# Second group's gathered rows in the activation buffers' upper halves, and the two later gathers beside the last expert of the group ahead

### What is the reference?

```python
def moe_ffn(h, router_w, router_bias, w_gate, w_up, w_down):
    ...
    _, gsel = lax.top_k(group_score, TOPK_GROUPS)          # 1 group of 4
    ...
    _, esel = lax.top_k(jnp.where(emask, score, NEG_INF_2), TOPK_EXPERTS)   # 2 experts in it
    ...
    y = jnp.zeros_like(t)
    for e in range(N_EXPERTS):                             # 16 experts, 2048 -> 512 -> 2048
        he = jax.nn.silu(t @ w_gate[e]) * (t @ w_up[e])
        y = y + combine[:, e:e + 1] * (he @ w_down[e])
    return y.reshape(b, s, d)
```

### What does the change do?

The second group's window (s = 1) goes to chunks 8 to 15 of the activation buffers `a_hi` and `a_lo`, which the s = 0 experts no longer need by then; the third's stays in `xw`. The drain stage is gone from the list: experts 7 and 11 have their down stage between the gate and the up stage of the next expert, like the others. The gather of the next group runs in four parts inside the gate stage of expert 7 (11), the down stage of expert 6 (10) and the up stage of expert 7 (11). `rows_hi` and `rows_lo` of the finished group move from the next expert's gate stage into the down stage itself, and the rounds of scatter and add stand one tile earlier.

```diff
--- before.py
+++ after.py
@@ -73,7 +73,7 @@
 
 EXPERTS = [x for j in range(4) for x in ((0, j), (3, j))] + [(s, j) for s in (1, 2) for j in range(4)]
 GATHERED_AS = {3: 1, 1: 2, 2: 3}
-DRAINED = {7: 1, 11: 2}
+FOLLOWED_BY = {7: 1, 11: 2}
 SCATTERED_IN = {8: 0, 12: 1}
 HT = 64
 
@@ -82,17 +82,12 @@
 
     out = [("gate", 0), ("up", 0)]
     for e in range(1, NE - 1):
-        out.append(("gate", e))
-        if e - 1 not in DRAINED:
-            out.append(("down", e - 1))
-        out.append(("up", e))
-        if e in DRAINED:
-            out.append(("drain", e))
+        out += [("gate", e), ("down", e - 1), ("up", e)]
     return out + [("gate", NE - 1), ("up", NE - 1), ("down", NE - 2), ("down", NE - 1)]
 
 
 STAGES = stages()
-STAGE_AT = {("down" if stage == "drain" else stage, e): BASE["moe"] + 4 * n for n, (stage, e) in enumerate(STAGES)}
+STAGE_AT = {(stage, e): BASE["moe"] + 4 * n for n, (stage, e) in enumerate(STAGES)}
 
 
 def gate_at(e):
@@ -392,6 +387,11 @@
         w_lo = sb("w_lo", [P, SPL, 2048], F32R)
         a_both = sb("a_both", [P, 2, DC, S], F32R)
         a_hi, a_lo = a_both[:, 0, :, :], a_both[:, 1, :, :]
+        xw2_hi, xw2_lo = (x[:, 8:16, :].rearrange("p c (h s) -> p (c h) s", h=2) for x in (a_hi, a_lo))
+
+        def window(s):
+            return (xw2_hi, xw2_lo) if s == 1 else (xw_hi, xw_lo)
+
         h_hi = sb("h_hi", [P, 4, S], F32R)
         h_lo = sb("h_lo", [P, 4, S], F32R)
         par = sb("par", [P, NPAR])
@@ -653,7 +653,7 @@
                     load_expert(gate_at(e), e, 0)
                 elif stage == "up":
                     load_expert(up_at(e), e, 1)
-                elif stage in ("down", "drain"):
+                else:
                     load_expert(down_at(e), e, 2)
             for p in range(8):
                 sp.wait_ge(W["final_ready"], p + 1)
@@ -1253,8 +1253,8 @@
                 n = P if s < 3 else HT
                 for b in part:
                     act.wait_ge(W["gathered"], 4 * GATHERED_AS[s] - 3 + b)
-                    src = psY[:, b, :] if s == 3 else psT[:, 0, 512 * (b % 2):512 * (b % 2) + 512]
-                    nc.scalar.activation(xw_hi[:, 4 * b:4 * b + 4, 0:n],
+                    src = psY[:, b, :] if s == 3 else psT[:, 0, 0:512]
+                    nc.scalar.activation(window(s)[0][:, 4 * b:4 * b + 4, 0:n],
                                          src.rearrange("p (c t) -> p c t", c=4)[:, :, 0:n],
                                          ACT.Copy).then_inc(W["window_hi"], 1)
 
@@ -1277,15 +1277,15 @@
             for stage, e in STAGES[:-1]:
                 s, j = EXPERTS[e]
                 if stage == "gate":
-                    before = EXPERTS[e - 1][0] if e and e - 1 not in DRAINED else None
+                    before = EXPERTS[e - 1][0] if e else None
                     for k in range(4):
                         if k == 0 and before == 3:
                             up_lower_rows(e - 1)
                         if before is not None and k == 2:
                             expert_hi(e - 1)
                         split(Tile(gate_at(e) + k + AHEAD))
-                        if e - 1 in DRAINED:
-                            rows_hi(e - 1, k)
+                        if k == 0 and e in FOLLOWED_BY:
+                            window_hi(FOLLOWED_BY[e], range(1))
                     expert_silu(e)
                 elif stage == "up":
                     for k in range(4):
@@ -1294,25 +1294,20 @@
                         if k == 2 and e == 2:
                             for n in range(4):
                                 group_sums(1, n)
-                        if k == 3 and e in DRAINED and s == 3:
-                            up_lower_rows(e)
                         split(Tile(up_at(e) + k + AHEAD))
-                elif stage == "down":
+                        if k == 1 and e in FOLLOWED_BY:
+                            window_hi(FOLLOWED_BY[e], range(3, 4))
+                else:
                     for k in range(4):
                         if k == 2 and e == NE - 2:
                             expert_hi(NE - 1)
                         split(Tile(down_at(e) + k + AHEAD))
                         if k == 1 and EXPERTS[e + 1][0] == 3:
                             folded_silu(e + 1)
-                else:
-                    into = DRAINED[e]
-                    window_hi(into, range(1))
-                    expert_hi(e)
-                    window_hi(into, range(1, 2))
-                    for k in range(4):
-                        split(Tile(down_at(e) + k + AHEAD))
-                        if k == 2:
-                            window_hi(into, range(2, 4))
+                        if k % 2 == 0 and e + 1 in FOLLOWED_BY:
+                            window_hi(FOLLOWED_BY[e + 1], range(1 + k // 2, 2 + k // 2))
+                        if e in FOLLOWED_BY:
+                            rows_hi(e, k)
             split(Tile(NT - 1))
             nc.scalar.activation(warm_root, zero, ACT.Sqrt)
 
@@ -2006,15 +2001,16 @@
                         last = nc.tensor.matmul(dst, xl, wh, start=False, stop=k == DC - 1)
                 last.then_inc(used, 1)
 
-            def window_part(t, part, j, half):
-
+            def window_part(t, part, s, j, half):
+
+                xh, xl = window(s)
                 dst = psT[:, part, 512 * half:512 * half + 512]
                 for i in range(4):
                     k = 4 * j + i
                     wh, wl = weights(t, 512 * i, 512)
-                    nc.tensor.matmul(dst, xw_hi[:, k, :], wh, start=k == 0, stop=False)
-                    nc.tensor.matmul(dst, xw_hi[:, k, :], wl, start=False, stop=False)
-                    last = nc.tensor.matmul(dst, xw_lo[:, k, :], wh, start=False, stop=k == DC - 1)
+                    nc.tensor.matmul(dst, xh[:, k, :], wh, start=k == 0, stop=False)
+                    nc.tensor.matmul(dst, xh[:, k, :], wl, start=False, stop=False)
+                    last = nc.tensor.matmul(dst, xl[:, k, :], wh, start=False, stop=k == DC - 1)
                 last.then_inc(used, 1)
 
             def stacked(dst, x, wh, wl, first, end):
@@ -2025,7 +2021,7 @@
                 nc.tensor.matmul(dst[0:HT], x[:, 0:HT], wl, start=False, stop=False)
                 return nc.tensor.matmul(dst, x, wh, start=False, stop=True)
 
-            def stacked_part(t, part, j, half):
+            def stacked_part(t, part, s, j, half):
 
                 dst = psT[:, part, 512 * half:512 * half + 512]
                 for i in range(4):
@@ -2050,7 +2046,7 @@
                 if part == 0:
                     g = 4 * GATHERED_AS[s]
                     pe.wait_ge(W["window_lo"], g)
-                (window_part if s < 3 else stacked_part)(t, part, k, j % 2)
+                (window_part if s < 3 else stacked_part)(t, part, s, k, j % 2)
 
             def turn(e):
 
@@ -2153,9 +2149,9 @@
                 if s == 3:
                     pe.wait_ge(W["perms_copied"], 1)
                 for b in part:
-                    dst = psY[:, b, :] if s == 3 else psT[:, 0, 512 * (b % 2):512 * (b % 2) + 512]
-                    if s < 3 and b > 1:
-                        pe.wait_ge(W["window_lo"], 4 * GATHERED_AS[s] - 5 + b)
+                    dst = psY[:, b, :] if s == 3 else psT[:, 0, 0:512]
+                    if s < 3 and b:
+                        pe.wait_ge(W["window_lo"], 4 * GATHERED_AS[s] - 4 + b)
                     for c in range(4):
                         for tt in range(2):
                             last = nc.tensor.matmul(dst[:, P * c:P * c + n],
@@ -2169,9 +2165,11 @@
                 if stage == "gate":
                     for k in range(4):
                         expert_part(e, 0, k)
-                        if k == 1 and e and e - 1 not in DRAINED:
+                        if k == 1 and e:
                             turn(e - 1)
-                        if k == 1 and e - 1 in SCATTERED_IN:
+                        if k == 0 and e in FOLLOWED_BY:
+                            gather(FOLLOWED_BY[e], range(1))
+                        if k == 0 and e - 1 in SCATTERED_IN:
                             scatter_round(SCATTERED_IN[e - 1], 1)
                 elif stage == "up":
                     for k in range(4):
@@ -2180,20 +2178,15 @@
                             gather(3, range(4))
                         if k == 0 and e in SCATTERED_IN:
                             scatter_round(SCATTERED_IN[e], 0)
-                elif stage == "down":
+                        if k == 1 and e in FOLLOWED_BY:
+                            gather(FOLLOWED_BY[e], range(3, 4))
+                else:
                     for n in range(4):
                         (window_down if s else big_down)(e, n)
                         if n == 1 and e == NE - 2:
                             turn(NE - 1)
-                else:
-                    pe.wait_ge(W["expert_silu"], e + 1)
-                    gather(DRAINED[e], range(1))
-                    turn(e)
```

(52 more changed lines are left out.)

### What did one profiled run look like?

The page is one execution under the profiler, slowest core; times in us unless marked ns, Lnnn a source line. Parts: engine busy times, 40 slices in busy tenths (PEclk is TensorE's granted clock), DMA queues, the critical chain, the costliest instruction groups (busy, mean ns, idle before and its releaser), DMA issues.

```text
span 2846.7 us, 44159 instructions
## 1 busy us (share of the span) xinstructions
PE 2792.0 (98%) x17174; PEld 2486.7 (87%) x17174; DVE 2205.7 (77%) x2765; ACT 1517.6 (53%) x1741; POOL 158.6 (6%) x227
## 2 busy tenths in 40 slices
PE   8999999999999999999999999999999999999998
PEld 8888888888888989999999989999898888788886
DVE  5775458999886899999999875555765777788887
ACT  5544564445555544444444454555544555566666
POOL 4000010100101000000000020111110000000000
PEclk9999999999999999999999999999999999999999
DMA  7574545555555588888788738444315777789895
GB/s 304 226 301 171 179 153 180 189 192 188 179 195 204 226 336 329 328 324 321 310 324 326 273 121 308 175 162 162 134 57 207 258 296 274 280 303 347 332 350 219
DMA packets 116251, 693.22 MB, mean 244 GB/s; under 512 B 14304, under 2 KB 27856, under 8 KB 35344
## 3 DMA queue, kind: packets, MB, share of 16 engines
q1 hardware_dynamic: 110384, 675.33, 63.1%
q10 hardware_dynamic: 4688, 11.01, 1.2%
q0 software_dynamic: 1040, 4.98, 0.5%
HBM read 680.79 MB, written 10.49 MB: 243 GB/s over the span
## 4 chain that ended last, share of the span: by engine, by line
PE 84%; DVE 8%; ACT 4%; issue 3%; DMA 2%; SPq 0%; DVEq 0%; ACTq 0%
PE psT L1393 12%; PE psT L1380 10%; PE psT L1367 6%; PE psT L1368 6%; PE psT L1369 6%; PE psT L1398 6%; PE psT L1381 5%; DVE w_lo L2227 4%; PE psT L1510 3%; ACT w_hi L672 2%; PE psT L2004 2%; PE psT L2006 2%; PE psT L2005 2%; PE psT L1512 1%; DMA raw<-tiles_dram 1%
## 5 line engine op out<-in xcount | busy, mean ns | idle before, releaser
L2227 DVE TENSOR_TENSOR w_lo<-raw,w_hi 128x2048 fp32r<-128x2048 f32 x531 | 1216.1, 2297 | 332.3 <-ACT w_hi L672 329.0
L672 ACT ACTIVATE w_hi<-raw 128x2048 fp32r<-128x2048 f32 x531 | 1011.3, 1910 | 367.9 <-PE psT L1369 124.5
L1380 PE MATMUL psT<-a_both,w_hi 128*128 128x512 f32 x1440 | 508.5, 398 | 3.4 <-issue 2.6
L1393 PE MATMUL psT<-a_both,w_hi 128*128 128x512 f32 x1504 | 472.8, 396 | 0.8 <-DVE pool L2563 0.8
L1381 PE MATMUL psT<-a_both,w_lo 128*128 128x256 f32 x1440 | 401.7, 279 | 0.0
L1398 PEld LDWEIGHTS psT<-a_both,w_lo 128*128 128x128 f32 x1504 | 282.5, 188 | 66.8
L1380 PEld LDWEIGHTS psT<-a_both,w_hi 128*128 128x128 f32 x1440 | 270.9, 188 | 67.2 <-issue 4.5
L1398 PE MATMUL psT<-a_both,w_lo 128*128 128x256 f32 x1504 | 295.4, 278 | 0.0
L1381 PEld LDWEIGHTS psT<-a_both,w_lo 128*128 128x128 f32 x1440 | 271.9, 189 | 0.3
L1367 PE MATMUL psT<-a_both,w_hi 128*128 128x256 f32 x784 | 228.8, 292 | 8.6 <-DVE pool L2388 3.2
L1393 PEld LDWEIGHTS psT<-a_both,w_hi 128*128 128x128 f32 x1504 | 229.1, 189 | 1.2 <-issue 1.1
(11 more groups left out here) (462 smaller groups left out, 5137.3 us busy)
## 6 DMA issues: line engine op xcount, KB each, us to landing
raw<-tiles_dram SPq DMA_DIRECT2D x531, 1024.0 KB, 5.1
pool<-ada_tiles_dram SPq DMA_DIRECT2D x96, 1024.0 KB, 4.9
bias_rows_dram<-pool ACTq DMA_DIRECT2D x1, 8192.0 KB, 56.1
pool<-bias_rows_dram SPq DMA_DIRECT2D x40, 128.0 KB, 4.4
raw<-tiles_dram SPq DMA_DIRECT2D x12, 256.0 KB, 8.1
pool<-bias_rows_dram SPq DMA_DIRECT2D x40, 64.0 KB, 4.6
pool<-mem_dram SPq DMA_DIRECT2D x4, 512.0 KB, 8.5
pool<-x_dram ACTq DMA_DIRECT2D x1, 2048.0 KB, 11.4
```

Of the source, the lines that this page charges most:

```text
L672: nc.scalar.activation(w_hi[:, t.k % SPL, :], raw[:, t.k % RAW, :], ACT.Copy).then_inc(hi_done, 1)
L1380: nc.tensor.matmul(dst.rearrange("p (h s) -> p h s", h=2), wh, a_both[:, :, a, :], start=first, stop=False)
L1393: nc.tensor.matmul(dst, w_hi[:, t.k % SPL, k * P:k * P + P], a_both[:, :, (k + at) % DC, :], start=k == 0, stop=False)
L2227: nc.vector.tensor_tensor(w_lo[:, t.k % SPL, :], raw[:, t.k % RAW, :], w_hi[:, t.k % SPL, :].bitcast(F32), ALU.subtract).then_inc(lo_done, 1)
```

### How fast was the old version?

| what | value |
| --- | --- |
| median of 3 runs | 2849.55 us (2848.0 to 2856.64) |
| the profiled execution, its time / its span | 2848.54 us / 2846.7 us |
| TensorE busy | 2792.0 us, 98% of the span |
| VectorE busy | 2205.7 us, 77% |
| ScalarE busy | 1517.6 us, 53% |
| chain that ended last | PE 84%, DVE 8%, ACT 4% |
| `w_lo` (L2227), one | 2297 ns, 531 times |
| `w_hi` (L672), one | 1910 ns, 531 times |

### Did it help?

Run time stayed within half a per cent, up by 0.39%.

The changed kernel takes 2861.7 us (median of 5 runs, 2857.8 to 2865.93) against 2851.56 us before (5 runs): ratio 1.0039, 95% interval 1.0024 to 1.0053. It is slower.

The account below looks back on a forecast made before the run. It took TensorE to bound the kernel around the change. Added waits of 13, 2.7 and 1.8 us (17.5), less idle gains of 4.4 and 3.4, made it about 10 us slower: 2859.5 us, range 2851 to 2867.

Parts of the forecast that it names:

- The ring: Down stage of expert 7: each round runs copy 1.92, remainder 2.28, add 0.68, upper half 0.61 in series, about 5.5 us.
- its whole wait of 13 us before the first scatter: First scatter round ready after 23.3 us; TensorE has four stacked tiles (7.40) and one window tile (2.8), so waits 13.
- Around the change TensorE sets the time: TensorE is the bound around the moved stages, idling only 1.69, 2.04 and 2.05 us in the stretches named.
- not removed, only moved: The gather products stay as TensorE work, moved under experts 6, 7, 10 and 11, so they save nothing themselves.
- So the gain is idle time: The change gains only TensorE's idle time: about 4.4 us of expert 7 and some 3.4 of expert 11.
- the 4.4 us of idle time: TensorE idle time of expert 7, booked as gained by the change: about 4.4 us.
- Its two rows: TensorE idle of 1.69 us in expert 7's lone down stage and 2.04 before the down stage of expert 8.
- The turn in the gate stage of expert 8: An added cost of 1.8 us at the turn in that gate stage.
- the down stage of expert 8 at 2.7: VectorE, late, adds about 2.7 us at the down stage of expert 8.
- Expert 11 gained as forecast: Idle time gained at expert 11: some 3.4 us, 1.8 in its lone stage and most of 2.05 before expert 12's down stage.
- The strongest way to the other side: VectorE and ScalarE run far enough ahead to hide the ring beneath queued tiles: 2842 us; faster by over 0.3% given 0.08.

Follow-up runs that it names:

- the ring open: The changed kernel with ScalarE's upper half of each row of expert 7 put one round later, behind the next weight copy; 2856.51 us against 2852.79, ratio 1.0007.

### Why was the prediction right, and which of its terms were not?

The forecast was 2859.5 us, slower; 2861.7 us were measured (ratio 1.0039, 1.0024 to 1.0053). Direction and size held, but the sum came out so near partly by luck, and it names a cause that is only part of the true one.

**The main cause.** The change costs time at expert 7 alone, for two reasons: a ring between ScalarE and VectorE, 7.1 us, and gathers moved to where TensorE has no idle time, 5.5 us, without a gain where they had stood, as far as the runs show; together 12.6 of the 13.2 us lost there, of which 3.3 come back at expert 11. With the lone down stage given back to expert 7 and the change kept for expert 11 the kernel took 2847.72 us against 2852.79 before (ratio 0.998, 0.9969 to 0.999).

**The ring was as predicted, its share of the wait was not told apart.** In the down stage of expert 7 the upper half of a row stands between two weight copies on ScalarE and needs VectorE's add, which stands behind the remainder of the first copy. Predicted was one round in about 5.5 us; the trace has 5.39 (1.9 + 2.3 + 0.7 + 0.6, with little overlap). With the upper half one round later and all else the same, the stretch from the up stage of expert 7 to the down stage of expert 8 fell from 72.3 to 65.2 us; with the ring alone put into the kernel before it grew from 64.6 to 71.4. Both say about 7 us. The price of a remainder is no accident of this kernel: the Trainium skill, "VectorE: DVE Perf Modes", section "The perf-mode tier table", gives 2293 ns for such a float32 operation on 2048 elements, and the trace has 2.28 to 2.29 us. The forecast laid its whole wait of 13 us before the first scatter to the ring; with the ring open 0.4 and 5.8 us of it stayed.

**The step that failed: "Around the change TensorE sets the time", and with it the gather products "not removed, only moved", "So the gain is idle time".** As a sum this holds: busy time stays, idle time changes, and the forecast's terms, with the 5.5 us of gathers put where they went, come close in all three stretches (5.5, 7.6 and -3.4 us; measured 5.5, 7.7 and -3.3). As a cause it does not: it says that without the ring the kernel gains its idle time. With the ring open the three stretches took 288.8 us together, 2.8 more than the 286.0 before. In the stretch from the up stage of expert 7 on both engines were busy for 93% before (VectorE 60.36, TensorE 60.21 of 64.6 us), and TensorE idle for 4.39; the gathers (three parts of 1.8 us) filled time in which TensorE would have waited. Taken out of there they freed nothing: with the ring open the stretch takes 65.2 us, and TensorE's idle time in it is 8.7 us instead of 4.4. No run moved the gathers alone; the nearest left 4 us of their products out of the kernel before, and the stretch stayed at 65.8 us. The first down product of expert 7 came no earlier there, which shows two of the three parts as hidden; for the third a stretch of half clock covers the answer, and it is argued from TensorE's later waits of 0.7 and 2.1 us. Put under the gate stage of expert 7 and the down stage of the large expert 6, where TensorE is busy 72.13 of 72.20 us, they cost their full length: 77.7 us. The Trainium skill, "Perfetto Trace Analysis", section "Optimization Strategy", says that a kernel can have several regimes and the most-contended engine change between them; the windows here agree in part: over the span TensorE is busy for 98% and VectorE for 77%, in this stretch they are level. So the 4.4 us of idle time that the forecast booked as gained at expert 7 were not to be had, ring or no ring. (Its two rows show 3.7 us; another 0.7 stood before the first scatter.)

**The waits, term by term.** TensorE's wait behind the ring was set at 13 us: it measured 3.3 and 8.3. The turn in the gate stage of expert 8 was set at 1.8 and measured 1.4; the down stage of expert 8 at 2.7 and 1.1: 14.1 us in place of 17.5. What these terms had too much, the clock made up, of which the forecast said nothing: after the 3.3 us wait the twelve products of one tile took 4.5 us instead of some 2.8, at a granted clock of 0.65, and the first scatter round took 3.6 us instead of 2.0, at 0.50; together about 3.5 us (busy time fell by 2.0 us where 5.5 us of gathers had left). That these two errors are of one size is luck. The Trainium skill, "TensorE: Matmul & The Clock Gate", section "What's actually happening", has the array at 1.2 GHz when idle and at 2.4 when busy; the trace agrees, with 0.43 us from product to product after the wait and 0.23 later.

**Expert 11 gained as forecast, not from where it was said to.** 3.3 us against 3.4, by luck again. Idle time fell only from 3.37 to 1.78 us from the down stage of expert 8 to that of expert 12; the other 1.7 us are the half clock that followed the wait of 2.07 us in the kernel before (0.84 over 11 us) and did not follow the shorter one of 1.05 us (1.00).

**The strongest way to the other side,** that the ring hides beneath tiles already split, failed: TensorE was through its four stacked tiles in 7.5 us and then waited 3.3 us for the first weight remainder of the ring and, one tile later, 8.3 us for the last rows. The 2842 us that it promised would not have come even so: with the ring open the kernel took 2856.51 us against 2852.79 before.

**What stays open.** With the ring open and the two scatter rounds of expert 7 later, the wait of 5.8 us before the first scatter only moved, most of it to the down stage of expert 8 (4.2 us). Whether another order of the same work in this stretch would beat the 63.7 us that it takes with the lone stage and the earlier scatter rounds was not tried.

### What carries over to other kernels?

Before moving work off a "lone" stage, look at its engine in the stage that it leaves and in the one that it enters, by the windows and waits of these stages and not by the share of the span: work of an engine that would wait anyway is free where it is, as far as it fits into the wait. And when an operation is put into a loop that another engine's loop feeds, write out one round of both program orders; if each engine's next step stands behind the other's last, the round costs the sum of all steps (here 5.39 us, where VectorE alone had 2.2 + 0.6 + 0.6 = 3.4 us to do). One round of delay for the dependent step opens it.

### What did the runs show of the hardware?

A wait of 2.1 us was followed by half clock in one place (0.84 over the 11 us behind the wait before the down stage of expert 8 in the kernel before) and not in another of the same length (1.00 over the 11 us behind that of expert 12). Two other traces with the same two waits, that of the ring put into the kernel before and that of the gather products left out, have 0.84 and 1.00 there as well. A wait of 4.2 us was followed by 0.73 over 11 us, and the waits of 1.05 us before the same two stages in the changed kernel by none. Less work for TensorE can so make its remaining work slower: with 4 us of gather products left out it idled 7.1 us instead of 4.4, and the granted clock of the stretch fell from 1.00 to 0.95.
